# A block-causal attention stage in float32: weighing the values with the unscaled probabilities as the stationary operand, and dividing the 64-column result instead of the probabilities

## The chip, the core and the metric

The kernel runs on one core of a Trainium2 chip. The metric is the device time of one execution in microseconds, taken as the median of several runs. The profile shows one further execution of the same program, engine by engine.

## The reference, cut to what matters

The layer is one block of a hybrid encoder with 1024 tokens of width 1024. Half of the mixing is an RWKV-7 recurrence, half is attention with 8 heads of 64 features, then come an output projection, a feed-forward part and a gate. Only the attention's last part is touched by the change. For each head and query it is

```
logits = einsum('bqhd,bqkhd->bqkh', qb, k_sel) * scale + bias
logits = where(valid[..., None], logits, NEG_INF)
probs = softmax(logits, axis=2)
o = einsum('bqkh,bqkhd->bqhd', probs, v_sel)
```

The kernel does not gather the 256 selected keys. It adds a mask of 0 or -1e30 to all logits of the causal keys, so a key that was not selected has the probability 0. A tile of 128 queries with number t (0 to 7) has t + 1 blocks of 128 keys.

## The kernel before

The kernel is written engine by engine: each engine has its own stream of instructions, in an order written out by hand, and semaphores join them. It runs stage after stage, with a block of code for each: the index scores and the projections (to some 494 us), the attention `attend` (some 494 to 634 us), the RWKV chunks, and then the output projection, the feed-forward part and the gate, which take the rest.

`attend` goes over 4 pairs of heads and 8 query tiles per pair, 32 tiles in all; k counts them. Inside a pair the tiles come in the order t = 7, 0, 6, 1, 5, 2, 4, 3. The two heads of a pair are e = 0 and 1. All of its matmuls are plain float32, and each such `matmul` call becomes two instructions (a transpose becomes one). One tile goes through these steps:

- `logits(k)` on TensorE, both heads: q times keys, up to 512 keys in one call, into `ps_s[e]`. The heads use the array's upper and lower 64 rows.
- `row_max(k, e)` on VectorE: adds mask and bias, writes the masked logits to the slot `pr[k % 3][e]` and takes the row's maximum; `negate` turns it into the bias of the exponential. GpSimd prepares the sum of mask and bias for the last two key blocks.
- `exponentials(k, e)` on ScalarE, in place in `pr`, with the row sums into `tot`.
- `divide(k)` on VectorE: reciprocal of the row sums, and then the two probability tiles (128 rows by up to 1024 columns) are multiplied by it in place.
- `turn(k, e)` on TensorE: t + 1 transposes of 128 by 128 into the one PSUM tile `ps_p`; `copy(k, e)` on ScalarE brings them to `ptr`, which has two slots of two heads.
- `weigh(k)` on TensorE, both heads after one another inside the loop over key blocks: the values (64 columns of `va`) are stationary, the turned probabilities (128 query columns) move. Head 0 lands in the output partitions 0 to 63 and head 1 in 64 to 127, so the result `ps_o[:, 0:128]` has features on partitions, which is the layout that the next stage reads.
- `copy_y(k)` on VectorE copies it to `yo`; after 8 tiles SyncE stores the pair.

The stream is software-pipelined with `AHEAD = 2`. In step k TensorE does `logits(k+2)`, `turn(k, 0)`, `weigh(k-1)`, `turn(k, 1)`. VectorE does `row_max(k+2)` for both heads, both `negate`, `divide(k+1)` and `copy_y(k-1)`. ScalarE does both `copy(k, e)` and both `exponentials(k+2, e)`. `logits(k+2)` waits until `row_max(k+1)` has read `ps_s`; `turn(k, e)` waits for its divided probabilities and until ScalarE has emptied `ps_p`.

Of the kernel before, what the change touches and what calls it, by code (L numbers as in the profile page):

```python
# [1886 lines left out]
def attend(nc, io, zT, y, mask, va, near):  # L1887
# [9 lines left out]
    with Scope(nc) as ctx:  # L1897
# [7 lines left out]
        ptr = [[ctx.sb(f"probs_transposed{v}{e}", [P, SEQ], F32) for e in range(2)] for v in range(2)]  # L1905
        top_far, top_near, neg = [ctx.sb(n, [P, 2], F32) for n in ("far_max", "near_max", "minus_row_max")]
        tot, inv = [ctx.sb(n, [P, 4, 2], F32) for n in ("row_sum", "inverse_sum")]
        yo = [ctx.sb(f"y_out{u}", [P, SEQ], F32) for u in range(2)]
        ps_s = [ctx.pb(f"ps_logits{e}", [P, SEQ], F32) for e in range(2)]
        ps_p = ctx.pb("ps_probs_transposed", [P, SEQ], F32)  # L1910
        ps_o = [ctx.pb(f"ps_o{v}", [P, HALF], F32) for v in range(2)]
        loaded, stored = [[ctx.sem(f"{n}{u}") for u in range(2)] for n in ("kq_loaded", "y_stored")]
        (il, set_up, scaled, scored, biased, maxed, negated, exped, turned, turned_copied, weighted, inverted, divided,
         done) = [ctx.sem(n) for n in ("ident_loaded", "set_up", "q_scaled", "scored", "biased", "maxed", "negated", "exped", "turned",
                                       "turned_copied", "weighted", "inverted", "divided", "tile_done")]
# [38 lines left out]
        def _(pe):  # L1954
            def logits(k):
# [12 lines left out]
            def turn(k, e):  # L1968
                p, t = tile(k)
                pe.wait_ge(divided, 2 * k + e + 1)  # L1970
# [6 lines left out]
            def weigh(k):  # L1977
                p, t = tile(k)
                pe.wait_ge(turned_copied, 2 * k + 2)
                if k >= 2:  # L1980
                    pe.wait_ge(done, k - 1)
                for b in range(t + 1):
                    for e in range(2):
                        f = slice(e * N, (e + 1) * N)
                        last = pe.matmul(ps_o[k % 2][f, 0:P], va[:, b, p, f], ptr[k % 2][e][:, b * P:(b + 1) * P], start=(b == 0), stop=(b == t))
                last.then_inc(weighted, 1)

            pe.wait_ge(il, 16)
            for k, (ahead, now, before, past) in steps():
                if ahead is not None:  # L1990
                    logits(ahead)
                if now is not None:
                    turn(now, 0)
                if before is not None:
                    weigh(before)
                if now is not None:
                    turn(now, 1)

        @block.scalar
        def _(act):  # L2000
# [4 lines left out]
            def copy(k, e):  # L2005
                p, t = tile(k)
                act.wait_ge(turned, 2 * k + e + 1)
                if k >= 2:
                    act.wait_ge(weighted, k - 1)
                act.activation(ptr[k % 2][e][:, 0:(t + 1) * P], ps_p[:, 0:(t + 1) * P], ACT.Copy).then_inc(turned_copied, 1)  # L2010
# [21 lines left out]
        def _(dve):  # L2032
# [4 lines left out]
            def copy_y(k):  # L2037
                p, t = tile(k)
                dve.wait_ge(weighted, k + 1)
                if k % TILES == 0 and p >= 2:  # L2040
                    dve.wait_ge(stored[p % 2], 16 * (p // 2))
                dve.tensor_copy(yo[p % 2][:, t * P:(t + 1) * P], ps_o[k % 2][:, 0:P]).then_inc(done, 1)
# [29 lines left out]
            def divide(k):  # L2072
                p, t = tile(k)
# [3 lines left out]
                for e in range(2):  # L2077
# [136 lines left out]
```

## Time and profile before

| | |
|---|---|
| median of 3 runs | 1868.51 us (1866.38 to 1869.98) |
| the profiled execution's own time | 1869.98 us |
| its span, first to last instruction | 1868.2 us |
| attention matmuls, first to last start | 493.2 to 633.9 us |
| instructions in the span | 34085 |

In the profile PE is TensorE's matmuls, PEld its weight loads (LDWEIGHTS), DVE VectorE, ACT ScalarE, POOL GpSimd and SP SyncE. A matmul's recorded duration holds its way through the array, so matmuls that follow each other overlap in the record; the time that one costs in a row of them is read from the span of a merged row and its count. `128*64` beside a matmul is the part of the array that it uses (rows by columns). Idle time is given with what ended it.

### The profile page before, as it was taken

The numbers are of one execution on the slowest core, as the hardware profiler recorded it, in microseconds if no ns is written. First come the engines' busy times: TensorE is split into PE (matmuls) and PEld (weight loads), VectorE is DVE, ScalarE is ACT, GpSimd is POOL, SyncE is SP. The second block draws the span as 40 slices with busy tenths as digits, with TensorE's granted clock in tenths as the row PEclk, the third lists the DMA queues.
The fourth block names the chain that finished last, engine by engine and source line by source line (L and its number), as shares of the span: only waits on it lengthen the run. The fifth ranks groups of instructions, "written<-read, shape, count | busy, mean of one in ns | idle before, by whom it ended". The sixth has DMA issues, their size and how long they took to land.

```text
span 1868.2 us, 34085 instructions
## 1 busy us (share of the span) xinstructions
PE 1710.1 (92%) x14120; PEld 1371.1 (73%) x14120; DVE 1151.4 (62%) x2145; ACT 764.9 (41%) x1207; POOL 318.3 (17%) x291
## 2 busy tenths in 40 slices
PE   8978999999688688897599999999999999999896
PEld 7735777778455478786478788888888888888685
DVE  3479899989588347676337565544446644444755
ACT  4264745565466433332244333322333322223541
POOL 1101233322133101222122110000021000001322
PEclk9998999999799889998599999999999999999998
DMA  4101134543110321300353332323332333233222
GB/s 137 35 3 42 47 116 118 158 160 113 47 46 25 150 86 49 94 13 14 124 189 102 100 92 91 102 91 101 94 98 91 120 106 101 91 101 94 78 77 90
DMA packets 87432, 167.53 MB, mean 90 GB/s; under 512 B 7216, under 2 KB 47824, under 8 KB 87280
## 3 DMA queue, kind: packets, MB, share of 16 engines
q1 hardware_dynamic: 86704, 164.32, 27.5%
q8 instruction: 112, 1.84, 0.4%
q10 hardware_dynamic: 576, 1.05, 0.2%
q14 instruction: 40, 0.33, 0.1%
HBM read 136.51 MB, written 28.84 MB: 89 GB/s over the span
## 4 chain that ended last, share of the span: by engine, by line
PE 48%; DVE 1%; ACT 1%; POOL 1%; DMA 0%; issue 0%; POOLq 0%; SPq 0%; ACTq 0%; DVEq 0%
PE acc L602 16%; PE acc L603 16%; PE acc L604 16%; DVE y L336 0%; DVE x L734 0%; DMA rows_raw<-y_rwkv 0%; PE post_spread L331 0%; POOL pre_squares_total L297 0%; DVE w_lo L670 0%; PE post_means L310 0%; POOL post_squares_total L297 0%; PE pre_spread L331 0%; PE pre_means L310 0%; ACT w_hi L506 0%; ACT ffn_hi_lo L567 0%
## 5 line engine op out<-in xcount | busy, mean ns | idle before, releaser
L602 PE MATMUL acc<-h_hi,w_hi 128*128 128x512 f32 x768 | 304.6, 397 | 21.8 <-DVE w_lo L670 15.8
L603 PE MATMUL acc<-h_lo,w_hi 128*128 128x512 f32 x768 | 300.8, 392 | 0.0
L604 PE MATMUL acc<-h_hi,w_lo 128*128 128x512 f32 x768 | 300.7, 392 | 0.0
L506 ACT ACTIVATE w_hi<-w_raw 128x1024 fp32r<-128x1024 f32 x160 | 168.4, 1053 | 142.6 <-DMA w_raw<-w_ffn 142.6
L670 DVE TENSOR_TENSOR w_lo<-w_raw,w_hi 128x1024 fp32r<-128x1024 f32 x160 | 206.5, 1292 | 7.5 <-ACT w_hi L506 7.5
L602 PE MATMUL acc<-ffn_hi_lo,w_hi 128*128 128x512 f32 x512 | 200.3, 391 | 1.3 <-DVE ffn_hi_lo L718 1.3
L604 PE MATMUL acc<-ffn_hi_lo,w_lo 128*128 128x512 f32 x512 | 199.2, 389 | 0.0
L603 PE MATMUL acc<-ffn_hi_lo,w_hi 128*128 128x512 f32 x512 | 199.2, 389 | 0.0
L602 PEld LDWEIGHTS acc<-h_hi,w_hi 128*128 128x128 f32 x768 | 145.1, 189 | 54.7 <-DVE w_lo L670 16.5
L297 POOL TENSOR_TENSOR post_squares_total<-post_squares_total,post_squares 128x512 f32<-128x512 f32 x40 | 57.3, 1433 | 693.5 <-ACT post_squares L290 692.0
L237 PE MATMUL z_acc<-h_hi,w_in_hi 128*128 128x512 f32 x416 | 165.8, 399 | 8.4 <-PEq L1827 8.4
L603 PEld LDWEIGHTS acc<-h_lo,w_hi 128*128 128x128 f32 x768 | 145.3, 189 | 31.5 <-issue 1.7
L604 PEld LDWEIGHTS acc<-h_hi,w_lo 128*128 128x128 f32 x768 | 145.3, 189 | 30.6
L238 PE MATMUL z_acc<-h_lo,w_in_hi 128*128 128x512 f32 x416 | 163.0, 392 | 0.0
L239 PE MATMUL z_acc<-h_hi,w_in_lo 128*128 128x512 f32 x416 | 162.9, 392 | 0.0
L695 DVE TENSOR_TENSOR y<-y,acc 128x1024 f32<-128x1024 f32 x56 | 68.4, 1221 | 147.5 <-PE acc L604 147.5
L686 DVE SCALAR_TENSOR_TENSOR relu_squared<-acc,relu_squared 128x512 f32<-128x512 f32 x64 | 44.3, 692 | 183.5 <-ACT relu_squared L533 183.5
L216 POOL TENSOR_TENSOR w_in_lo<-w_in_raw,w_in_hi 128x1024 fp32r<-128x1024 f32 x31 | 80.2, 2588 | 284.1 <-ACT w_in_hi L212 255.0
L533 ACT ACTIVATE relu_squared<-acc 128x512 f32<-128x512 f32 x64 | 38.3, 598 | 204.4 <-PE acc L604 204.4
L602 PEld LDWEIGHTS acc<-ffn_hi_lo,w_hi 128*128 128x128 f32 x512 | 96.1, 188 | 21.9 <-DVE ffn_hi_lo L718 1.7
L603 PEld LDWEIGHTS acc<-ffn_hi_lo,w_hi 128*128 128x128 f32 x512 | 96.1, 188 | 20.3 <-issue 0.5
L604 PEld LDWEIGHTS acc<-ffn_hi_lo,w_lo 128*128 128x128 f32 x512 | 96.1, 188 | 20.0
(301 smaller groups left out, 3439.5 us busy)
## 6 DMA issues: line engine op xcount, KB each, us to landing
w_raw<-w_ffn SPq DMA_DIRECT2D x128, 512.0 KB, 3.5
w_in_raw<-w_in SPq DMA_DIRECT2D x31, 512.0 KB, 3.6
rwkv_factors<-rs_then_masks_and_values SPq DMA_DIRECT2D x28, 512.0 KB, 6.4
factors<-rwkv_factors SPq DMA_DIRECT2D x32, 448.0 KB, 6.8
w_raw<-w_out SPq DMA_DIRECT2D x16, 512.0 KB, 3.6
w_raw<-w_gate SPq DMA_DIRECT2D x16, 512.0 KB, 3.5
rs_then_masks_and_values<-xT SPq DMA_DIRECT2D x16, 256.0 KB, 6.3
x<-xT SPq DMA_DIRECT2D x16, 256.0 KB, 4.0
```

What stands on the lines that cost most here:

```text
L216: pool.tensor_tensor(self.lo[u][:, :], self.raw[:, u, :], self.hi[u][:, :].bitcast(F32), ALU.subtract).then_inc(self.split, 1)
L237: pe.matmul(acc[:, cut], w.hi[u][:, col], hi[:, k, cut], start=(k == 0), stop=False)
L238: pe.matmul(acc[:, cut], w.hi[u][:, col], lo[:, k, cut], start=False, stop=False)
L239: last = pe.matmul(acc[:, cut], w.lo[u][:, col], hi[:, k, cut], start=False, stop=(k == kblocks - 1))
L297: pool.tensor_tensor(self.total[:, :], self.total[:, :], self.sq[:, n % self.ring, :], ALU.add).then_inc(self.added, 1)
L506: act.activation(wh[:, g % RING, :], w_raw[:, g % RING, :], ACT.Copy).then_inc(rounded, 1)
L602: pe.matmul(out, w_hi, a_hi, start=first, stop=False)
L603: pe.matmul(out, w_hi, a_lo, start=False, stop=False)
L604: return pe.matmul(out, w_lo, a_hi, start=False, stop=last)
L670: dve.tensor_tensor(wl[:, b, :], w_raw[:, b, :], wh[:, b, :].bitcast(F32), ALU.subtract).then_inc(split, 1)
L686: dve.scalar_tensor_tensor(sq[:, n % 2, :], out, 0.0, sq[:, n % 2, :], ALU.max, ALU.mult).then_inc(freed, 1)
L695: dve.tensor_tensor(to, to, both, ALU.add).then_inc(freed, 1)
```

## The change

The probabilities stay unscaled. `turn(k, e)` waits for the exponential itself. `weigh` is split by head: `weigh(k, 0)` is at the end of TensorE's step k and `weigh(k, 1)` in the middle of step k + 1. In it the operands change places: the turned probabilities (128 columns) are stationary, and 64 columns of the values move, so the result has queries on partitions, head e in the columns 64e to 64e + 63 of `ps_o`. `divide(k)` now comes after the weighing: two multiplications of 128 by 64 from PSUM into the new tile `o`. Since the next stage wants features on partitions, TensorE turns `o` back with one transpose per tile, `turn_o(k)`, into the columns 128 to 255 of the same PSUM bank, and `copy_y(k)` reads it there. TensorE's step k is then `turn_o(k-2)`, `logits(k+2)`, `turn(k, 0)`, `weigh(k-1, 1)`, `turn(k, 1)`, `weigh(k, 0)`; VectorE's is `copy_y(k-2)`, the row maxima and negations of k + 2, and `divide(k-1)`. `ptr` has one slot instead of two.

```diff
--- before.py
+++ after.py
@@ -1902,17 +1902,18 @@
         qs = [ctx.sb(f"queries_scaled{u}", [P, SEQ], F32) for u in range(2)]
         mh = [[ctx.sb(f"near_mask_and_bias{v}{e}", [P, BWIN], F32) for e in range(2)] for v in range(2)]
         pr = [[ctx.sb(f"probs{v}{e}", [P, SEQ], F32) for e in range(2)] for v in range(AHEAD + 1)]
-        ptr = [[ctx.sb(f"probs_transposed{v}{e}", [P, SEQ], F32) for e in range(2)] for v in range(2)]
+        ptr = [ctx.sb(f"probs_transposed{e}", [P, SEQ], F32) for e in range(2)]
         top_far, top_near, neg = [ctx.sb(n, [P, 2], F32) for n in ("far_max", "near_max", "minus_row_max")]
         tot, inv = [ctx.sb(n, [P, 4, 2], F32) for n in ("row_sum", "inverse_sum")]
+        o = ctx.sb("o", [P, 2, P], F32)
         yo = [ctx.sb(f"y_out{u}", [P, SEQ], F32) for u in range(2)]
         ps_s = [ctx.pb(f"ps_logits{e}", [P, SEQ], F32) for e in range(2)]
         ps_p = ctx.pb("ps_probs_transposed", [P, SEQ], F32)
-        ps_o = [ctx.pb(f"ps_o{v}", [P, HALF], F32) for v in range(2)]
+        ps_o = [ctx.pb(f"ps_o_and_transposed{v}", [P, HALF], F32) for v in range(2)]
         loaded, stored = [[ctx.sem(f"{n}{u}") for u in range(2)] for n in ("kq_loaded", "y_stored")]
-        (il, set_up, scaled, scored, biased, maxed, negated, exped, turned, turned_copied, weighted, inverted, divided,
+        (il, set_up, scaled, scored, biased, maxed, negated, exped, turned, turned_copied, weighted, inverted, o_ready, o_turned,
          done) = [ctx.sem(n) for n in ("ident_loaded", "set_up", "q_scaled", "scored", "biased", "maxed", "negated", "exped", "turned",
-                                       "turned_copied", "weighted", "inverted", "divided", "tile_done")]
+                                       "turned_copied", "weighted", "inverted", "o_ready", "o_turned", "tile_done")]
         block = ctx.enter_context(nc.Block())
 
         tile = lambda k: (k // TILES, ORDER[k % TILES])
@@ -1952,6 +1953,10 @@
 
         @block.tensor
         def _(pe):
+            def turn_o(k):
+                pe.wait_ge(o_ready, k + 1)
+                pe.transpose(ps_o[k % 2][:, P:2 * P], o[:, k % 2, :], ident[:, :]).then_inc(o_turned, 1)
+
             def logits(k):
                 p, t = tile(k)
                 keys = (t + 1) * P
@@ -1967,34 +1972,36 @@
 
             def turn(k, e):
                 p, t = tile(k)
-                pe.wait_ge(divided, 2 * k + e + 1)
+                pe.wait_ge(exped, 2 * k + e + 1)
                 if k >= 1 or e == 1:
                     pe.wait_ge(turned_copied, 2 * k + e)
                 for b in range(t + 1):
                     last = pe.transpose(ps_p[:, b * P:(b + 1) * P], pr[k % (AHEAD + 1)][e][:, b * P:(b + 1) * P], ident[:, :])
                 last.then_inc(turned, 1)
 
-            def weigh(k):
+            def weigh(k, e):
                 p, t = tile(k)
-                pe.wait_ge(turned_copied, 2 * k + 2)
-                if k >= 2:
+                pe.wait_ge(turned_copied, 2 * k + e + 1)
+                if e == 0 and k >= 2:
                     pe.wait_ge(done, k - 1)
                 for b in range(t + 1):
-                    for e in range(2):
-                        f = slice(e * N, (e + 1) * N)
-                        last = pe.matmul(ps_o[k % 2][f, 0:P], va[:, b, p, f], ptr[k % 2][e][:, b * P:(b + 1) * P], start=(b == 0), stop=(b == t))
+                    last = pe.matmul(ps_o[k % 2][:, e * N:(e + 1) * N], ptr[e][:, b * P:(b + 1) * P], va[:, b, p, e * N:(e + 1) * N],
+                                     start=(b == 0), stop=(b == t))
                 last.then_inc(weighted, 1)
 
             pe.wait_ge(il, 16)
             for k, (ahead, now, before, past) in steps():
+                if past is not None:
+                    turn_o(past)
                 if ahead is not None:
                     logits(ahead)
                 if now is not None:
                     turn(now, 0)
                 if before is not None:
-                    weigh(before)
+                    weigh(before, 1)
                 if now is not None:
                     turn(now, 1)
+                    weigh(now, 0)
 
         @block.scalar
         def _(act):
@@ -2005,9 +2012,9 @@
             def copy(k, e):
                 p, t = tile(k)
                 act.wait_ge(turned, 2 * k + e + 1)
-                if k >= 2:
-                    act.wait_ge(weighted, k - 1)
-                act.activation(ptr[k % 2][e][:, 0:(t + 1) * P], ps_p[:, 0:(t + 1) * P], ACT.Copy).then_inc(turned_copied, 1)
+                if k >= 1:
+                    act.wait_ge(weighted, 2 * (k - 1) + e + 1)
+                act.activation(ptr[e][:, 0:(t + 1) * P], ps_p[:, 0:(t + 1) * P], ACT.Copy).then_inc(turned_copied, 1)
 
             def exponentials(k, e):
                 p, t = tile(k)
@@ -2036,10 +2043,10 @@
 
             def copy_y(k):
                 p, t = tile(k)
-                dve.wait_ge(weighted, k + 1)
+                dve.wait_ge(o_turned, k + 1)
                 if k % TILES == 0 and p >= 2:
                     dve.wait_ge(stored[p % 2], 16 * (p // 2))
-                dve.tensor_copy(yo[p % 2][:, t * P:(t + 1) * P], ps_o[k % 2][:, 0:P]).then_inc(done, 1)
+                dve.tensor_copy(yo[p % 2][:, t * P:(t + 1) * P], ps_o[k % 2][:, P:2 * P]).then_inc(done, 1)
 
             def row_max(k, e):
 
@@ -2070,24 +2077,26 @@
                     dve.tensor_scalar(neg[:, e:e + 1], top_near[:, e:e + 1], -1.0, None, ALU.mult).then_inc(negated, 1)
 
             def divide(k):
-                p, t = tile(k)
                 dve.wait_ge(exped, 2 * k + 2)
                 dve.reciprocal(inv[:, k % 4, :], tot[:, k % 4, :]).then_inc(inverted, 1)
                 dve.wait_ge(inverted, k + 1)
-                for e in range(2):
-                    x = pr[k % (AHEAD + 1)][e][:, 0:(t + 1) * P]
-                    dve.tensor_scalar(x, x, inv[:, k % 4, e:e + 1], None, ALU.mult).then_inc(divided, 1)
+                dve.wait_ge(weighted, 2 * k + 2)
+                if k >= 2:
+                    dve.wait_ge(o_turned, k - 1)
+                for h in range(2):
+                    last = dve.tensor_scalar(o[:, k % 2, h * N:(h + 1) * N], ps_o[k % 2][:, h * N:(h + 1) * N], inv[:, k % 4, h:h + 1], None, ALU.mult)
+                last.then_inc(o_ready, 1)
 
             for k, (ahead, now, before, past) in steps():
+                if past is not None:
+                    copy_y(past)
                 if ahead is not None:
                     row_max(ahead, 0)
                     row_max(ahead, 1)
                     negate(ahead, 0)
                     negate(ahead, 1)
-                if 0 <= k + 1 < COUNT:
-                    divide(k + 1)
                 if before is not None:
-                    copy_y(before)
+                    divide(before)
 
 
 def build(nc, io, zT, y_rwkv, y_attn):
```

## Rows read from the trace of the kernel before

**Rows 1.** The page's head: the span, then busy time by engine.

```profile
span 1868.2 us, 34085 instructions
PE 1710.1 (92%) x14120; PEld 1371.1 (73%) x14120; DVE 1151.4 (62%) x2145; ACT 764.9 (41%) x1207; POOL 318.3 (17%) x291
```

**Rows 2.** Busy time in windows: columns window, us, PE, PEld, DVE, ACT, POOL, clock, DMA.

```profile
527.40:592.83 65.43, 58.44 (x530) 38.73 (x529) 54.90 (x209) 45.98 (x98) 22.00 (x32) 1.00 0.12 44
```

**Rows 3.** Waits of PE in 527.40 to 592.83 us: total, times, longest.

```profile
PE ps_probs_transposed L1974 <- ACT probs_transposed L2010: 4.3, 10, 0.7
PE ps_probs_transposed L1974 <- DVE probs L2079: 1.7, 2, 0.8
PE ps_logits L1965 <- DVE near_max L2059: 0.8, 2, 0.4
```

**Rows 4.** PE's timeline over one pair's period: start, duration, instruction, count, idle before.

```profile
560.12 1.99 PE L1965 MATMUL ps_logits<-keys,queries_scaled 64*128 64x512 f32 x8
...
564.84 0.49 PE L1965 MATMUL ps_logits<-keys,queries_scaled 64*128 64x128 f32 x4 [0.41 <-DVE near_max L2059]
566.17 0.66 PE L1974 MATMUL ps_probs_transposed<-identity,probs 128*128 128x128 f32 x4 [0.84 <-DVE probs L2079]
...
574.89 0.30 PE L1974 MATMUL ps_probs_transposed<-identity,probs 128*128 128x128 f32 x1 [0.57 <-ACT probs_transposed L2010]
575.12 1.97 PE L1985 MATMUL ps_o<-probs_transposed,rs_then_masks_and_values 128*64 128x128 f32 x32
...
582.96 0.41 PE L1974 MATMUL ps_probs_transposed<-identity,probs 128*128 128x128 f32 x2 [0.26 <-ACT probs_transposed L2010]
...
592.83 0.70 PE L1965 MATMUL ps_logits<-keys,queries_scaled 64*128 64x512 f32 x2
```

**Rows 5.** The same window as in rows 2, line 1985 alone (PE, PEld).

```profile
527.40:592.83 65.43, 19.25 (x288) 15.39 (x288) 1.00 0.12 44
```

**Rows 6.** Timeline near the end: float32 weight loads of 128 columns, one-column matmuls.

```profile
1848.84 1.87 PEld L310 LDWEIGHTS post_means<-mean_column,post_squares 128*128 128x128 f32 x16
1848.87 1.93 PE L310 MATMUL post_means<-mean_column,post_squares 128*128 128x1 f32 x16
```

**Rows 7.** Timeline in the RWKV stage: a float32 matmul of 256 moving columns.

```profile
720.14 0.30 PEld L1586 LDWEIGHTS ps_pieces<-factors,shape_table 128*128 128x128 f32 x2
720.24 0.60 PE L1586 MATMUL ps_pieces<-factors,shape_table 128*128 128x256 f32 x2
```

**Rows 8.** Groups of VectorE instructions in 505 to 638 us: busy, mean ns, idle before.

```profile
L2079 DVE TENSOR_SCALAR probs<-probs,inverse_sum 128x128 f32<-128x128 f32 (+7 forms) x62 | 30.2, 529 | 1.1
...
L2042 DVE COPY y_out<-ps_o 128x128 f32<-128x128 f32 x32 | 9.1, 284 | 5.0 <-PE ps_o L1985 5.0
```

**Rows 9.** VectorE's timeline around the row maxima of an eight-block tile.

```profile
562.16 0.96 DVE L2057 CUSTOM_DVE_ANT_0 probs<-ps_logits,rs_then_masks_and_values 128x768 f32<-128x768 f32 x1 [1.02 <-PE ps_logits L1965]
...
565.44 0.15 DVE L2075 RECIPROCAL inverse_sum<-row_sum 128x2 f32<-128x2 f32 x1
```

**Rows 10.** Timeline of the stage's end.

```profile
631.70 0.66 PE L1974 MATMUL ps_probs_transposed<-identity,probs 128*128 128x128 f32 x4
...
633.04 1.09 PE L1985 MATMUL ps_o<-probs_transposed,rs_then_masks_and_values 128*64 128x128 f32 x16 [0.69 <-ACT probs_transposed L2010]
```

**Rows 11.** PE's timeline in the first 50 us.

```profile
30.34 0.63 PE L902 MATMUL acc<-h_hi,w_in_lo 128*128 128x512 f32 x1
30.76 1.70 PE L772 MATMUL pre_means<-mean_column,pre_squares 128*128 128x1 f32 x8
...
49.42 0.40 PE L902 MATMUL acc<-h_hi,w_in_lo 128*128 128x512 f32 x1
```

**Rows 12.** Window in the RWKV stage, columns as in rows 2.

```profile
877.40:925.10 47.70, 22.22 (x248) 17.83 (x249) 18.08 (x58) 8.33 (x17) 12.14 (x20) 0.50 0.31 100
```

**Rows 13.** PE's timeline in the feed-forward part.

```profile
1200.13 0.39 PE L603 MATMUL acc<-h_lo,w_hi 128*128 128x512 f32 x1
1200.36 0.39 PE L604 MATMUL acc<-h_hi,w_lo 128*128 128x512 f32 x1
```

## The prediction, made before the changed kernel was run

> **What bounds the kernel now.** I began with the page's head, then took busy time and waits in the attention stage alone, and last the timeline of one pair of heads. Over the whole span TensorE's matmuls are busy 92% of the time and no other engine over 62% [rows 1], but that share is carried by the long dense stages, so it says nothing about this one. The window of two whole pairs does: of 65.4 us TensorE is busy 58.4, VectorE 54.9, ScalarE 46.0, at the full clock, and there is hardly any DMA [rows 2]. TensorE is closest to the bound, VectorE is not far behind, and the two hand work to each other in every step. TensorE's real waits are few: 4.3 us for ScalarE's copies out of `ps_p`, 1.7 for the divided probabilities, 0.8 for the row maxima, so 6.8 us in two pairs or 3.4 in one [rows 3]. The timeline puts a place to them. A pair takes from 560.12 to 592.83, 32.7 us [rows 4]. In it four gaps stand before a `logits` or the first `turn` of a step (0.41, 0.84, 0.57, 0.26, together 2.1 us); the others, 1.3 us, stand before the second `turn`, which needs `ps_p` emptied. So the stage is TensorE's own work for nine tenths, and a change pays here if it shortens TensorE's list or the 3.4 us of waits, and costs what it adds to the list.
>
> **What it takes from VectorE.** The 64 multiplications of whole probability tiles go: 62 of them are 30.2 us, 529 ns each [rows 8]. In their place come 64 of 128 by 64 out of PSUM. No such form is in the trace. Above it stands the copy of 128 columns out of PSUM, 284 ns [rows 8]; below it the reciprocal of two columns, 0.15 us [rows 9]. I take 0.22, near the middle, so 14 us. VectorE gets some 16 us lighter in 140, 4 us per pair. That is worth only what TensorE waited for it, and it is not the bound.
>
> **What it takes from TensorE's waits.** `turn(k, 0)` now needs only the exponential, which is queued on ScalarE a step earlier. And `weigh(k, 0)` and `logits` now stand between the second `turn` of one step and the first of the next, so ScalarE's copy (some 1 us at most) ends under them; `logits` itself comes later too, so the row maxima are done. The four gaps go: 2.1 us per pair. The gaps before the second `turn` stay: what covers the copy there is `weigh(k-1, 1)` instead of `weigh(k-1)`, and by the next term the two take about as long.
>
> **What the swapped weighing costs.** This is the large term. Before, an eight-block tile is 32 instructions of 64 stationary and 128 moving columns, and they take 1.97 us [rows 4]; less 0.25 for filling and draining the array that is 0.054 us each. They are this cheap because the two heads use the two halves of the array's columns, so that two run side by side. All the weighing of two pairs is 19.25 us of TensorE's record, 9.6 per pair [rows 5]. After the change the number of instructions is the same, 288 per two pairs, but each loads 128 stationary columns into the whole array, and nothing runs beside it. What does such an instruction cost? Rows 6 show it almost alone: float32, a load of 128 columns, and a matmul with a single moving column. Sixteen take 1.93 us, and their loads 1.87, with nothing left to stream, so the load is the pace: 0.11 to 0.12 us each. Does the streaming of 64 columns add to this? There is a row of two float32 matmuls of 256 columns [rows 7]: the second load starts 0.11 after the first, while the first matmul runs, and the pair takes 0.60 for two of about 0.38. So the loads run under a matmul, and the matmuls are 0.22 apart, which for 64 columns would be some 0.055, half of what the load takes. The 64 columns hide under the next load. One head of an eight-block tile has 16 such instructions, so about 1.95 us: what both heads took before. The weighing doubles. With 0.112 for each of the 144 instructions of a pair and 0.22 for filling and draining each of its 16 groups (1.93 less 15 times 0.112 is 0.25 [rows 6]) it is 16.1 + 3.5 = 19.6 us against 9.6; I take +9.8 per pair. The bounds: if the streaming were added to the load, 0.055 more for each, +7.9 more per pair; if loading were no slower than now, the groups' filling alone, +1.8 instead of +9.8.
>
> The Trainium skill, TensorEngine Tiling, section Performance Considerations, advises the reverse of this edit: where the free dimension of the right-hand side is at most 64, swap stationary and streaming operands and use two column tiles. The kernel before has that form, and rows 4 agree that it pays: two heads for the time of one. By the page's "up to 2x" undoing it would double the weighing, as the loads do.
>
> **What is added.** `turn_o` is one transpose per tile between other work. A lone one holds TensorE 0.23 us up to the next instruction (574.89 to 575.12 [rows 4]), so 8 of them are 1.8 us per pair. It also ties TensorE to VectorE: at the start of step k + 1 it needs `divide(k-1)`, which is last in VectorE's step k, and `logits` is queued behind it. With each of the eight steps set against VectorE's list, only one does not fit, where `logits(k+2)` is that of the eight-block tile: from 562.16 to the end of the reciprocal at 565.59 are 3.4 us of maxima and negations [rows 9], and 0.5 us for the two products follow, to 566.1; TensorE's own list after those logits end (turn 0.7, weigh 0.9, turn 0.7, weigh 1.3) takes 3.6, to 565.7. So 0.4 us per pair. After an eight-block `weigh(k-1, 1)` the divisions (0.5 and a hand-over) just fit under the small second `turn` and `weigh(k, 0)`, 0.65 us. No DMA, no GpSimd instruction and no wait of SyncE is moved; the store of `y` waits for the same count. The shorter `ptr` costs nothing, because its slot is freed a step before it is written.
>
> **The end of the stage.** Before, it runs turn, wait for a copy, weigh of both heads 1.09, copy [rows 10]. After, `weigh(31, 0)` of 1.1 fills that wait, but then follow `turn_o(30)`, `weigh(31, 1)`, the division, `turn_o(31)` and the copy: about 1.7 us more.
>
> **The sum.** Per pair -2.1 + 9.8 + 1.8 + 0.4 = +9.9; four pairs +39.6; the end +1.7: +41 us. The span goes from 1868.2 to 1909. The profiled execution had 1869.98, 1.5 above the median of 1868.51, so on the median I forecast 1910 us, 2.2% slower.
>
> **The rivals.**
> *The weighing costs what moves through it.* For it speaks that half as many columns move. If a weight load cost nothing and a moving column were as cheap as in the dense stage, where 512 columns come every 0.23 us [rows 13], 64 would take 0.03 us: 576 instructions of 0.03 instead of 0.054 save 14 us. Then per pair -2.1 + 1.8 + 0.4 + 1.8 (the filling of 8 more groups) = +1.9, four times 7.6, and 1.7, less 14: -5, so 1864 us, faster. It decides if the spacing is under 0.038 us (the 9.3 over 576 below 0.054). Against it stand rows 6: one moving column, and still 0.11. The Trainium skill, TensorE: Matmul & The Clock Gate, section Back-to-back issue gap, has about 60 cycles for any matmul of 1 to 64 columns, which read alone gives this rival.
> *Loading and streaming share one pace as now* (0.054 each): +7.6 and +1.7, 1878. Rows 6 speak against it.
> *Pairs of load and matmul pack closer than in rows 6.* If they were spaced 0.08, about halfway between the old form and rows 6, the weighing adds 576 times 0.026, 15, to those 9: 1893. The same page and section has about 81 ns as the sustained pace of load and matmul pairs at 128 columns. Rows 6 contradict it for float32, but with one moving column only.
> *Streaming is added to the load:* 576 times 0.055, 32 more, 1942. Rows 7 speak against it.
> *TensorE's clock falls.* In the first 50 us eight of the one-column matmuls took 1.70 us, near twice the pace of rows 6, and a matmul that later takes 0.40 took 0.63 [rows 11]: by these durations the engine was at the lower of its two levels, 1.2 GHz, with load-bound work in the mix. In the RWKV stage it stood at 0.50 for 47.7 us with TensorE busy 22.2 of them [rows 12]. The new stage is load-bound for half of its time. A fall during a quarter of the stage, 44 us of work on two thirds of which the clock acts, costs some 30 us: 1940. Against it: matmuls still stream for more than half of each pair, and the clock was 1.00 here before [rows 2].
>
> **How the numbers follow.** The forecast 0.73 (its own range 1902 to 1918: the load at 0.109 to 0.12, the wait at `turn_o` 0 to 1 us per pair); clock 0.08; added streaming 0.05; closer packing 0.06; same pace 0.04; moving columns 0.04. A difference of 0.2%, 3.7 us, is about what a measurement of this kernel can tell from none. Only the last case is faster; a mixture of it with the fourth could land within 0.2%: faster 0.03, same 0.02, slower 0.95. The range reaches down to the closer packing and up into the clock case: 1893 to 1932.
>
> **What would show it.** The new weighing's records: loads of 128 columns spaced 0.11 us, 16 in about 1.9 us. TensorE's waits for the division and for ScalarE before the first `turn` gone, and a new one for `o` of some 0.4 us once a pair. A period of 42 to 43 us for a pair, with VectorE busy under 60% of it. Clock 1.00 throughout. The forecast is wrong if the loads are closer together, if the clock column shows 0.50 in the stage, or if `turn_o` waits in every step. A pair's period then tells which.

## The result, and the profile after

| | before | after |
|---|---|---|
| median | 1867.45 us (4 runs, 1865.51 to 1869.98) | 1894.64 us (4 runs, 1893.94 to 1898.31) |
| ratio after / before | | 1.0162, interval 1.0138 to 1.0185 |
| span of the profiled execution | 1868.2 us | 1894.0 us |
| period of a pair of heads | 32.7 us | 39.7 us |

The change makes the kernel slower, by 27 us, not by 41. One of the 31 executions of the changed kernel on record, at 3018.52 us and a mean granted clock of 0.652, is a slow run and stands in no number here. The loss lies in the attention stage. From its first matmul to its last copy the profile has 141.3 us before (493.2 to 634.5) and 167.2 after (495.2 to 662.4), 25.9 more. The three `logits` of an eight-block tile that start a period stood at 527.41, 560.12 and 592.83; they now stand at 534.53, 574.23 and 613.93. The stage begins 2.0 us later and the stages behind it give 2.1 back; the change touches neither, and which part of them moved was not followed up.

TensorE's timeline over the period from 574.23 on (start, duration, instruction, count, idle before), to be read beside [rows 4]:

```profile
574.23 1.99 PE L1970 MATMUL ps_logits<-keys,queries_scaled 64*128 64x512 f32 x8
...
577.80 0.74 PE L1979 MATMUL ps_probs_transposed<-identity,probs 128*128 128x128 f32 x5 [0.27 <-ACT probs_transposed L2017]
578.37 1.23 PE L1988 MATMUL ps_o_and_transposed<-rs_then_masks_and_values,probs_transposed 128*128 128x64 f32 x10
580.26 0.33 PE L1958 MATMUL ps_o_and_transposed<-identity,o 128*128 128x128 f32 x1 [0.66 <-DVE o L2087]
...
588.89 1.90 PE L1988 MATMUL ps_o_and_transposed<-rs_then_masks_and_values,probs_transposed 128*128 128x64 f32 x16
590.62 0.28 PE L1958 MATMUL ps_o_and_transposed<-identity,o 128*128 128x128 f32 x1
590.83 0.70 PE L1970 MATMUL ps_logits<-keys,queries_scaled 64*128 64x256 f32 x4
...
593.37 0.28 PE L1979 MATMUL ps_probs_transposed<-identity,probs 128*128 128x128 f32 x1
593.48 0.33 PE L1988 MATMUL ps_o_and_transposed<-rs_then_masks_and_values,probs_transposed 128*128 128x64 f32 x2
594.16 0.33 PE L1958 MATMUL ps_o_and_transposed<-identity,o 128*128 128x128 f32 x1 [0.34 <-DVE o L2087]
...
597.99 0.96 PE L1979 MATMUL ps_probs_transposed<-identity,probs 128*128 128x128 f32 x7 [0.93 <-ACT probs_transposed L2017]
```

One head of an eight-block tile is 16 matmuls in 1.90 us, where 32 for both heads took 1.97. But the next instruction now starts at 590.62, which is 0.17 before the recorded end (588.89 + 1.90); before, it started at the very end (575.12 + 1.97 = 577.09, next 577.10). The first waits of a step are gone, as forecast, and there are waits for `o` and before the second turn.

The loads of two groups of the new weighing, one of 8 and one of 16 (start, duration, as above):

```profile
582.83 0.97 PEld L1988 LDWEIGHTS ps_o_and_transposed<-rs_then_masks_and_values,probs_transposed 128*128 128x128 f32 x8
588.78 1.87 PEld L1988 LDWEIGHTS ps_o_and_transposed<-rs_then_masks_and_values,probs_transposed 128*128 128x128 f32 x16
```

Eight loads more take 0.90 us more, so they are 0.112 apart, as in [rows 6], and sixteen take the same 1.87. A window over one period gives the engines' shares (PE, PEld, DVE, ACT, POOL, clock, DMA), and a second one line 1988 alone; they answer to [rows 2, 5], which are over two periods:

```profile
554.71:594.41 39.70, 36.20 (x273) 28.86 (x272) 24.41 (x104) 23.32 (x51) 10.96 (x16) 1.00 0.11 41
```

```profile
554.71:594.41 39.70, 17.80 (x144) 17.38 (x144) 1.00 0.11 41
```

VectorE falls from 27.4 to 24.4 us per pair (3.0, where 4 was forecast; 61% of the period, where under 60% was) and TensorE rises from 29.2 to 36.2; the weighing's record goes from 9.6 to 17.8, at the full clock. The new division (VectorE's groups in 505 to 638 us) costs 279 ns for 64 columns, not 220:

```profile
L2087 DVE TENSOR_SCALAR o<-ps_o_and_transposed,inverse_sum 128x64 f32<-128x64 f32 x50 | 11.9, 279 | 7.3 <-DVE inverse_sum L2081 5.7 <-PE ps_o_and_transposed L1988 1.0
```

Adding up the rows of TensorE's timeline over one period, each from its start to its end, then the idle time, and what a row overlaps with the next, gives this account per pair of heads, in us:

| | before | after | forecast of the difference |
|---|---|---|---|
| weighing, less its overlap with what follows | 9.6 | 17.8 - 1.3 = 16.5 | +9.8; measured +6.9 |
| turns, less overlap | 11.1 - 1.1 = 10.0 | 11.0 - 2.6 = 8.4 | 0; -1.6 |
| `turn_o`, less overlap | | 2.4 - 0.6 = 1.9 | +1.8; +1.9 |
| logits, less overlap | 9.6 | 9.4 | 0; -0.2 |
| idle before `logits` and the first turn | 2.1 | 0 | -2.1; -2.1 |
| idle before the second turn | 1.4 | 2.2 | 0; +0.7 |
| idle before `turn_o` | | 1.3 | +0.4; +1.3 |
| sum | 32.7 | 39.7 | +9.9; +7.0 |

### The profile page after: what moved, and what is told of

It reads as the page before. It is cut to its first block, busy times and chain, and to the rows that moved or that the text cites. A ratio compares the mean times of both kernels' runs of the same rounds, so it can differ in the third digit from the quotient of the medians.

```text
span 1894.0 us, 34183 instructions
## 1 busy us (share of the span) xinstructions
PE 1736.9 (92%) x14152; PEld 1409.3 (74%) x14152; DVE 1138.6 (60%) x2145; ACT 766.0 (40%) x1207; POOL 318.0 (17%) x291
## 4 chain that ended last, share of the span: by engine, by line
PE 47%; DVE 1%; POOL 1%; ACT 1%; DMA 0%; issue 0%; POOLq 0%; SPq 0%; DVEq 0%; ACTq 0%
PE acc L602 15%; PE acc L603 15%; PE acc L604 15%; DVE y L336 0%; DVE x L734 0%; DMA rows_raw<-y_rwkv 0%; PE post_means L310 0%; PE post_spread L331 0%; POOL pre_squares_total L297 0%; DVE w_lo L670 0%; POOL post_squares_total L297 0%; PE pre_spread L331 0%; PE pre_means L310 0%; ACT w_hi L506 0%; ACT ffn_hi_lo L567 0%
## 5 line engine op out<-in xcount | busy, mean ns | idle before, releaser
L603 PEld LDWEIGHTS acc<-h_lo,w_hi 128*128 128x128 f32 x768 | 145.6, 190 | 31.7 <-issue 1.7
```

Source lines behind the costliest of these rows:

```text
L603: pe.matmul(out, w_hi, a_lo, start=False, stop=False)
```

## The experiments

The comparisons are with runs of the kernel before on the same chip. They stand in the order in which they were made. Each diff shows the lines that decide; what else the edit needs is named in the text.

**Without the multiplications.** In the kernel before, `divide` keeps only its reciprocal, and the first turn waits for the exponential; the output is not divided.

```diff
-                pe.wait_ge(divided, 2 * k + e + 1)
+                pe.wait_ge(exped, 2 * k + e + 1)
-                for e in range(2):
-                    x = pr[k % (AHEAD + 1)][e][:, 0:(t + 1) * P]
-                    dve.tensor_scalar(x, x, inv[:, k % 4, e:e + 1], None, ALU.mult).then_inc(divided, 1)
```

> The kernel before without the 64 multiplications of the probability tiles (the reciprocals stay; the output is therefore not divided by the row sums), with the first turn waiting for the exponential. It measures what VectorE's relief is worth by itself. If TensorE is the bound, only its waits can be won: the four gaps of 2.1 us per pair, 8 us in all, so about 1859. The rival, that VectorE paces the stage as much as TensorE does, gives back a good part of its 31 us of multiplications: 1845 or less.

Measured: 1867.91 against 1866.24, ratio 1.0008 (0.9997 to 1.0019), period 32.7. Neither theory: 31 us less on VectorE win nothing, not even the waits. The timeline of that kernel shows where the wait goes:

```profile
565.06 1.14 ACT L2018 ACTIVATE probs<-probs,minus_row_max 128x1024 f32<-128x1024 f32 x1
565.30 0.63 PE L1974 MATMUL ps_probs_transposed<-identity,probs 128*128 128x128 f32 x4
...
566.19 1.14 ACT L2018 ACTIVATE probs<-probs,minus_row_max 128x1024 f32<-128x1024 f32 x1
...
567.33 0.58 ACT L2010 ACTIVATE probs_transposed<-ps_probs_transposed 128x512 f32<-128x512 f32 x1
...
568.05 0.63 PE L1974 MATMUL ps_probs_transposed<-identity,probs 128*128 128x128 f32 x4 [0.87 <-ACT probs_transposed L2010]
```

The first turn of the four-block tile starts 0.87 us earlier than in [rows 4] (565.30 for 566.17), but its copy stands behind two exponentials of the eight-block tile on ScalarE and runs at 567.33 either way. The second turn stays at 568.05. The other first waits (0.57, 0.26) were for copies, not for VectorE.

**The old operands in the new order.** In the changed kernel, values stationary again, heads still split; division and `turn_o` act on the other layout, so the output is not the reference's.

```diff
-                    last = pe.matmul(ps_o[k % 2][:, e * N:(e + 1) * N], ptr[e][:, b * P:(b + 1) * P], va[:, b, p, e * N:(e + 1) * N],
+                    last = pe.matmul(ps_o[k % 2][e * N:(e + 1) * N, 0:P], va[:, b, p, e * N:(e + 1) * N], ptr[e][:, b * P:(b + 1) * P],
```

> The changed kernel with one edit taken back: in weigh the 64 value columns are stationary again and the 128 query columns move, head e in the partitions 64e and up; the heads stay split over the step, and the division and turn_o act on this other layout (so the output is not the reference's). Theory of the array's shape: without a neighbour in the other column half each instruction streams 128 columns at 0.107 us, the same pace as the 128-column load, but every passage between a 128*64 matmul and a 128*128 transpose again costs the 0.1 to 0.17 us that the changed kernel no longer pays; less what falls under waits, 2 to 3 us per pair more than the changed kernel, 1903 to 1906. Rival, the shape is free: the same as the changed kernel, 1895. Rival, the 64-column load is what made the old form cheap: some 30 us less, 1865.

Measured: 1901.44, ratio 1.0208 (1.0177 to 1.0239). By time alone that interval touches the changed kernel's; the period is 41.9, 2.2 more than the changed kernel's, at the full clock in both. A 64-column load is no cheaper once the heads are apart. In its timeline:

```profile
549.64 1.96 PE L1988 MATMUL ps_o_and_transposed<-probs_transposed,rs_then_masks_and_values 128*64 128x128 f32 x16
551.53 0.33 PE L1958 MATMUL ps_o_and_transposed<-identity,o 128*128 128x128 f32 x1
```

16 of them hold TensorE 1.89 us (549.64 to 551.53), against 1.73 in the changed kernel (588.89 to 590.62). Added up as in the table, TensorE's own work grows by 3.8 us per pair and its waits shrink by 1.7. The overlaps fall from 5.1 to 3.0 us. The weighing, less overlap, is 18.5; a group of 8 is recorded at 1.09 us and one of 16 at 1.96, so an instruction costs 0.109, and 18.5 less 144 times 0.109 leaves 2.8 us, 0.17 for each of the 16 groups.

**Twice the moving columns.** In the changed kernel both heads' 128 value columns move, and half of the result is thrown away.

```diff
-                    last = pe.matmul(ps_o[k % 2][:, e * N:(e + 1) * N], ptr[e][:, b * P:(b + 1) * P], va[:, b, p, e * N:(e + 1) * N],
+                    last = pe.matmul(ps_o[k % 2][:, (2 + e) * P:(3 + e) * P], ptr[e][:, b * P:(b + 1) * P], va[:, b, p, :],
```

> The changed kernel with 128 instead of 64 moving columns in weigh (both heads' values, of which the half of the other head is thrown away), results in the columns 256 to 511 of the bank. If the load of 128 stationary columns is the pace, twice the moving columns cost nothing: 1895, spacing still 0.11 us. If the streaming counts beside the load, 576 times 0.053 us, 31 us more: 1925. If moving columns alone were the pace the same 31.

Measured: 1899.78 (1894.4 to 1900.46), ratio 1.0176 (1.0157 to 1.0195), which overlaps the changed kernel's interval. The period is 40.0, 0.3 more:

```profile
588.12 1.95 PE L1988 MATMUL ps_o_and_transposed<-rs_then_masks_and_values,probs_transposed 128*128 128x128 f32 x16
589.90 0.27 PE L1958 MATMUL ps_o_and_transposed<-identity,o 128*128 128x128 f32 x1
```

1.95 instead of 1.90: one last stream of 0.05 at the end of a group, and nothing per instruction. The load of 128 stationary columns is the pace.

**`turn_o` later.** In the changed kernel `turn_o(k-2)` stands behind `logits(k+2)`, and `copy_y(k-2)` behind VectorE's negations.

```diff
+                if ahead is not None:
+                    logits(ahead)
                 if past is not None:
                     turn_o(past)
-                if ahead is not None:
-                    logits(ahead)
```

> The changed kernel with turn_o behind logits in TensorE's step and copy_y behind the row maxima in VectorE's. If the wait of TensorE for the divided result (1.3 us per pair in the changed kernel's profile) is a stall of the order alone, it goes: 5 us less, 1890. Rival: logits had filled other waits, and the 1.3 us come back before the second turn or in the row maxima: 1895.

Measured: 1908.41 (1898.8 to 1911.19), ratio 1.0219 (1.019 to 1.0249): slower than the changed kernel. The wait for `o` is gone, but `weigh(k, 0)` waits for `copy_y`, which now stands behind VectorE's negations, 2.1 us in a period. In the profiled execution the clock also falls (timeline, then two windows):

```profile
543.17 2.29 PE L1988 MATMUL ps_o_and_transposed<-rs_then_masks_and_values,probs_transposed 128*128 128x64 f32 x10 [1.31 <-DVE y_out L2049]
```

```profile
543.30:557.00 13.70, 13.70 (x58) 11.14 (x59) 3.49 (x17) 4.46 (x11) 1.89 (x3) 0.50 0.00 0
591.10:601.30 10.20, 10.20 (x45) 8.24 (x44) 1.45 (x10) 3.90 (x9) 1.41 (x2) 0.50 0.01 2
```

Ten matmuls of the weighing take 2.29 us there instead of 1.23. TensorE is busy throughout the two stretches at 1.2 GHz, 23.9 us together; the same work at the full clock would take about half, so by this estimate they carry some 12 of the 14 us that this kernel stands above the changed one. The executions agree: one took 1898.8 us at a mean granted clock of 0.965, only 4 above the changed kernel, and the other three 1908 to 1911 at 0.957 to 0.960. By that one execution the new order costs little by itself, and most of the loss is the clock.

**The whole array in the old kernel.** The kernel before with 128 stationary value columns, head after head, and two quadrant copies by `copy_y`; no swap, no `turn_o`.

```diff
-                for b in range(t + 1):
-                    for e in range(2):
-                        f = slice(e * N, (e + 1) * N)
-                        last = pe.matmul(ps_o[k % 2][f, 0:P], va[:, b, p, f], ptr[k % 2][e][:, b * P:(b + 1) * P], start=(b == 0), stop=(b == t))
+                for e in range(2):
+                    for b in range(t + 1):
+                        last = pe.matmul(ps_o[k % 2][:, e * P:(e + 1) * P], va[:, b, p, :], ptr[k % 2][e][:, b * P:(b + 1) * P], start=(b == 0), stop=(b == t))
```

> The kernel before with one edit: weigh makes 128 value columns (both heads' features) stationary instead of 64 and does head 0, then head 1, each into 128 columns of its own of ps_o; copy_y takes the two quadrants that are wanted. So the moving side stays 128 query columns, nothing runs side by side, and no operands are swapped, no division is moved, no turn_o added. Theory of the array's shape: 0.109 us for each instruction (+6.1 per pair for the weighing), but the passages to and from the transposes overlap as in the changed kernel (some 1.3 us for the weighing and 0.6 to 1.5 for the turns less), part of which falls to waits: +4 to +5.5 per pair, 1883 to 1889. Rival, the overlaps came from the new order of the step and not from the shape: +6.5 per pair or more, 1892 or above.

Measured: 1887.47, ratio 1.0095 (1.0074 to 1.0115), period 37.8 to 37.9, 5.1 more than before. Its timeline:

```profile
585.40 0.30 PE L1974 MATMUL ps_probs_transposed<-identity,probs 128*128 128x128 f32 x1 [0.57 <-ACT probs_transposed L2009]
585.68 3.81 PE L1984 MATMUL ps_o<-probs_transposed,rs_then_masks_and_values 128*128 128x128 f32 x32
589.32 0.27 PE L1974 MATMUL ps_probs_transposed<-identity,probs 128*128 128x128 f32 x1
```

The next transpose starts at 589.32, 0.17 before 585.68 + 3.81. So the overlap comes with the array's shape, in the old order of the step too. In the account the weighing rises by 6.9 us to 16.5, as in the changed kernel; the turns overlap 0.8 more, and 1.0 of waits is filled.

**The order of the other engines, in the kernel before.** `divide(k+1)` ahead of the row maxima:

```diff
+                if 0 <= k + 1 < COUNT:
+                    divide(k + 1)
                 if ahead is not None:
                     row_max(ahead, 0)
```

> The kernel before with divide(k+1) ahead of the row maxima of k+2 in VectorE's step, so that the probabilities are divided before TensorE asks for them. The run without the multiplications had the same period, since the second turn waits anyway for a copy that ScalarE does only after two exponentials. Theory: no gain, the same 1867 or a little more, as the row maxima start later. Rival, the order of VectorE's list is what costs the 0.84 us: 3 us less.

Measured: 1905.22, ratio 1.0185 (1.0164 to 1.0206), period 41.1, much worse than either theory. VectorE now waits for ScalarE's exponentials and holds up the maxima, for which TensorE waits (two waits over one period, then its window):

```profile
DVE inverse_sum L2075 <- ACT probs L2018: 13.1, 8, 3.1
PE ps_logits L1965 <- DVE near_max L2059: 7.2, 5, 1.8
```

```profile
577.73:618.90 41.17, 31.06 (x264) 20.66 (x265) 27.52 (x105) 23.65 (x49) 10.94 (x17) 0.96 0.04 16
```

Waits are not the whole loss. The granted clock is 0.96 in that period, and TensorE is busy 31.1 us with work that took 29.2 before: 1.8 of the 8.4 us more are the clock.

Copies and exponentials alternating on ScalarE:

```diff
-                for e in range(2):
-                    if now is not None:
-                        copy(now, e)
-                for e in range(2):
-                    if ahead is not None:
-                        exponentials(ahead, e)
+                if now is not None:
+                    copy(now, 0)
+                if 0 <= k + AHEAD - 1 < COUNT:
+                    exponentials(k + AHEAD - 1, 1)
+                if now is not None:
+                    copy(now, 1)
+                if ahead is not None:
+                    exponentials(ahead, 0)
```

> The kernel before with ScalarE's step reordered: copy(k, 0), exponential(k+1, 1), copy(k, 1), exponential(k+2, 0) instead of both copies and then both exponentials, so a copy is never behind more than one exponential. If the queue of ScalarE is what gives the saved wait back (0.87 us before the second turn of a four-block tile), that goes, 0.8 us per pair, 3 us less, 1863; a wait for the divided probabilities may stand in its place, since the second head's exponential is now one step later. Rival: the exponential between the two copies delays the second copy, which the next turn needs, and it gets slower by 0.5 us a step, 1880.

Measured: 1869.82 against 1870.91, ratio 0.9994 (0.9978 to 1.001). The period is 32.5 where the clock is 1.00. The wait for the copy is gone, the one for the divided probabilities is back at 0.83: no gain. The next period of the same trace takes 34.1, since the clock fell in it:

```profile
529.21:561.75 32.54, 29.07 (x266) 19.38 (x265) 25.94 (x105) 23.11 (x49) 11.00 (x16) 1.00 0.14 50
561.75:595.84 34.09, 30.64 (x265) 20.60 (x264) 25.97 (x105) 23.10 (x49) 10.98 (x16) 0.95 0.09 37
```

That order, and `turn(k, 0)`, `logits(k+2)`, `turn(k, 1)`, `weigh(k-2)` on TensorE with three slots of `ptr`:

```diff
-                if ahead is not None:
-                    logits(ahead)
                 if now is not None:
                     turn(now, 0)
-                if before is not None:
-                    weigh(before)
+                if ahead is not None:
+                    logits(ahead)
                 if now is not None:
                     turn(now, 1)
+                if past is not None:
+                    weigh(past)
```

> The run with alternating copies and exponentials, and TensorE's step in the order turn(k, 0), logits(k+2), turn(k, 1), weigh(k-2), with three slots of ptr. The large work of k+2 and k-2 now stands behind both turns of a large tile, where ScalarE empties ps_p. If TensorE's 3.5 us of waits per pair are a matter of order, half to all of them go: 1855 to 1860. Rival: ScalarE's own list (copies, exponentials, hand-overs) fills the period, and the waits only move: 1867 or more.

Measured: 1903.38, ratio 1.0184 (1.0162 to 1.0207), period 41.0. The wait for the copies fell to 0.4 us, and a larger one took its place, since the turn comes before the divided tiles are ready. Here too the clock adds to it, 0.96 in this period with TensorE busy 30.9 us instead of 29.2:

```profile
PE ps_probs_transposed L1974 <- DVE probs L2081: 9.8, 8, 2.2
PE ps_probs_transposed L1974 <- ACT probs_transposed L2010: 0.4, 1, 0.4
```

```profile
580.86:621.89 41.03, 30.91 (x265) 20.21 (x264) 27.91 (x104) 23.90 (x49) 11.39 (x16) 0.96 0.05 21
```

**What is left without the swap.** The changed kernel with the old, side-by-side weighing at its old place and two slots of `ptr`; late division, `turn_o` and `copy_y` stay, on the other layout (so the output is not the reference's).

```diff
-                    weigh(before, 1)
+                    weigh(before)
...
-                    weigh(now, 0)
```

> The changed kernel with the old weigh of both heads side by side (64 value columns stationary) at its old place in the middle of the step and two slots of ptr again; the late division, turn_o and copy_y stay as changed, on this other layout (so the output is not the reference's). It takes the swap and the split out of the change and leaves the rest. If the swapped weighing is the whole of the loss, what is left is the gain of the division (none, by the run without the multiplications) and turn_o, 1.9 us per pair plus its wait for VectorE of 0.3 to 1.3: a period of 35 to 36 and 1876 to 1881. Rival: turn_o's wait grows when the step is short, since VectorE's maxima then end later than TensorE's list; then 1885 or more.

Measured: 1887.29, ratio 1.0108 (1.0091 to 1.0124), period 37.4. The rival won: TensorE waits for `o` in every step, 4.7 us per pair, longest after the step of the eight-block `logits` (the waits over one period, then the timeline):

```profile
PE ps_o_and_transposed L1958 <- DVE o L2087: 4.7, 8, 1.7
```

```profile
574.18 0.33 PE L1958 MATMUL ps_o_and_transposed<-identity,o 128*128 128x128 f32 x1 [1.72 <-DVE o L2087]
```

So late division and `turn_o` alone cost 4.7 us per pair (2.1 of work, most of the rest waits), the whole-array weighing alone 5.1, and both together only 7.0: the longer weighing fills the waits for `o`, which are 4.7 here and 1.3 in the changed kernel.

**Both waits of the four-block tile.** The kernel without the multiplications, with ScalarE's alternating order (diffs above).

> The kernel before without the multiplications and with copies and exponentials alternating on ScalarE (the output is not divided by the row sums). Each edit alone left the period of a pair at 32.5 to 32.7 us. If the two waits at the four-block tile hide each other (0.84 for the divided probabilities, 0.87 for the copy behind two exponentials), both together win 0.8 us per pair: a period of 31.9, 3 us less, 1864. Rival: the wait has a third source, and the period stays at 32.6.

Measured: 1864.21 against 1868.44, ratio 0.9982 (0.9967 to 0.9997), period 31.7, that is 1.0 less. Each edit alone had won 0.0 and 0.2. The two waits hid each other. Over one period TensorE now waits only for this:

```profile
PE ps_probs_transposed L1974 <- ACT probs_transposed L2010: 2.1, 5, 0.7
PE ps_logits L1965 <- DVE near_max L2061: 0.4, 1, 0.4
```

**The late weighing without the multiplications.**

> The kernel with weigh two tiles later and alternating copies (1903), here without the multiplications and with the turn waiting for the exponential (the output is not divided). In that kernel's profile TensorE waits 31 us for the divided probabilities. If that wait is all that the order costs, the period falls from 41 to 30 or 31: 1858. Rival: VectorE's row maxima, which start later in this order, or ScalarE's list take its place: 34 or more, 1870 and up.

Measured: 1867.03 against 1868.44, ratio 0.9993 (0.9978 to 1.0008), period 31.7. The 9.8 us were the divided tiles, as the theory had it, but the order wins nothing over the run before; its forecast of 30 to 31 missed. No kernel here that computes the reference beats the one before.

## Why the prediction was right, and where it was off

The direction held, and so did the main mechanism, the load of 128 stationary columns as the pace. The size, 41 us for 27, did not: 9.9 us per pair were forecast and 7.0 measured. That 1894.64 still lies in the stated range is partly luck. The forecast's own range was 1902 to 1918; the stated one reaches down to 1893 for the sake of the rival in which loads and matmuls pack closer, and that rival's mechanism is not there, for the loads are 0.112 apart. The filling and draining was put too high and the overlap of the turns left out; the waits were put too low.

- *VectorE's relief is worth only TensorE's waits.* Right, and even that was too kind: by itself it is worth nothing (ratio 1.0008). The replacement was priced at 0.22 us and takes 0.279.
- *The first waits go, 2.1 us per pair.* They went. But 0.7 came back before the second turn, a term put at nothing: the weighing of one head covers the copy for about 0.2 us less than both heads did.
- *The weighing is paced by the 128-column load.* Right: 16 in 1.90 us, 0.112 apart as forecast, and 128 moving columns cost nearly the same as 64. The weighing goes from 9.6 to 16.5, not to 19.6. **The failed term is the filling and draining, 0.22 us for each of 16 groups (3.5 per pair).** It measured 0.4 (16.5 less 144 times 0.112), and the turns, put at no change, overlapped 1.6 more. The rows that it was taken from hold the fill and drain of a group standing alone. I had not separated two things in [rows 4]: a 128\*64 weighing followed by a 128\*128 transpose shows no overlap (577.09, 577.10), and I read that as the price of any change of work. The old-operand run and the whole-array run show that it is the price of changing the array's shape: with the narrow form the groups cost 2.8 us per pair again. The number of stationary columns does not explain it, since the logits' matmuls, which load 128 columns on half of the rows, also overlap a transpose by only 0.07 (590.62 + 0.28 against 590.83). The Trainium skill, TensorEngine Tiling, section Key Properties, says that changing the tiling mode drains TensorE; the traces agree, with 0.17 us of overlap lost after each weighing and 0.1 before it in the kernel before.
- *`turn_o`.* Its 1.8 us of work measured 1.9. Its wait was put at 0.4, for the eight-block `logits` alone, and measured 1.3: 0.66 there and twice 0.34 after an eight- or seven-block tile, where the divisions were said to "just fit" under 0.65 us of cover. That cover was reckoned with filling and draining; it measures 0.45 (from 593.37 to the end of the next row, 593.48 + 0.33).
- *The end of the stage*, +1.7: from the last turn's end to the last copy's end it is 2.1 before and 3.1 after, +1.0. The first eight tiles cost 5.1 more instead of 7.0. The clock is below 1.00 for part of them in both kernels; why they lose less was not followed up.
- *The clock's rival* did not come true in the profiled execution of the changed kernel, where the periods stand at 1.00. But three of the executions on record took 1905.43, 1908.51 and 1908.74 us at a mean granted clock of 0.955 to 0.957, against 0.961 to 0.966 for the faster ones; in which stage the clock fell there is not on record. Nearby the rival is real: the run with `turn_o` later fell to 1.2 GHz twice inside the stage, and the traces with the division first, with alternating copies and with the late weighing fell for shorter stretches. What decides it stays open.
- *The advice on the reverse edit* (swap, and two column tiles) holds here, with a size: the weighing takes 1.7 times as long in the whole-array form (9.6 and 16.5), and that form alone costs 5.1 us per pair.

## What to carry to other kernels

Price a float32 matmul with few moving columns by the load of its stationary side, and ask what ran beside it in the other half of the array: here halving the moved columns saved nothing, and giving up the side-by-side form cost 5 us in 33. Charge a drain, in float32 as here, only where consecutive instructions change the array's shape; a fill and drain read from a group that stands alone is too much. And in a ring of engines a removed wait is worth nothing while a second one ends at the same moment: take both away in one experiment before pricing either.

## What the runs showed of the hardware that was not expected

Between float32 matmuls and transposes that both use the whole array, the next begins 0.17 us before the recorded end of the last; between a half-array form and a whole-array form it begins 0.0 to 0.07 us before it. The recorded ends are modelled, but the starts say the same: from a group of 16 to the next instruction it is 1.89 us with the narrow form, 1.73 with the whole-array form, and 1.78 with the latter when 128 columns move as in the former. A load of 128 float32 columns hides a stream of 64 or of 128 columns nearly alike (1.90 and 1.95 us for 16).

The clock can fall to 1.2 GHz in this stage while TensorE is busy. In the run with `turn_o` later a wait of 1.31 us stood before 13.7 us at the lower clock. The wait alone does not explain it: the kernel with the old weighing in the changed frame waits 1.7 us for `o` once in each period, and its clock stays at 1.00 from 530.8 to 643 us; in the run with alternating copies the clock fell after a wait of 0.83 us, which the kernel before has too, at 1.00:

```profile
567.78 0.66 PE L1974 MATMUL ps_probs_transposed<-identity,probs 128*128 128x128 f32 x4 [0.83 <-DVE probs L2081]
568.37 2.31 PE L1985 MATMUL ps_o<-probs_transposed,rs_then_masks_and_values 128*64 128x128 f32 x20
```
